# Feed-forward input products: 42 of the groups by seven half-sized products instead of eight

### What is the reference?

```python
D_MODEL, SEQ, DEPTH, D_FF, D_FF_2 = 1024, 512, 2, 2816, 4096

def swiglu(h, w_in, w_out):
    gu = h @ w_in
    a, b = gu[..., :D_FF], gu[..., D_FF:]
    return (jax.nn.silu(a) * b) @ w_out

for l in range(DEPTH):
    x = x + 0.5 * swiglu(rmsnorm(x, norm_ffn1[l]), w_ffn1_in[l], w_ffn1_out[l])
    h = rmsnorm(x, norm_mix[l])
    x = x + mixing_sublayer(h, ...)
    x = x + 0.5 * swiglu(rmsnorm(x, norm_ffn2[l]), w_ffn2_in[l], w_ffn2_out[l])
x = rmsnorm(x, norm_final)
...
x = x + jnp.square(jax.nn.relu(hm @ w_mlp_in)) @ w_mlp_out
```

### Which lines change?

In three feed-forwards (the second of layer 0, both of layer 1) 14 of the 22 input groups are computed by seven products of half-sized blocks: weights in four blocks of 512 rows by 128 columns, the input in four blocks of 512 features by 256 tokens. Four combinations of the input blocks ("forms") are made once for each feed-forward, on ScalarE and VectorE; four sums of weight blocks are made for each group on GpSimd. A product is 12 matmuls of 256 columns. The group runs in four beats, the last two of them interleaved with the beats of the next group; ScalarE copies four partial results out of PSUM and VectorE adds or subtracts three more. All seven products' weights are split. The PSUM banks and load buffers are handed out from pools, with seven of each in those stages. Pieces of a feed-forward have at most 12 hidden tiles, so the squared-ReLU one has three pieces (12, 10, 10) instead of two of 16; its groups stay plain. The preparation of the memory and one table load are moved.

```diff
-HID = 16
+HID = 12
+QUARTER = UNIT // 2
+LEFT, RIGHT = slice(0, S // 2), slice(S // 2, S)
+FORMS = ("difference", "second", "third", "fourth")
+MORE_RAW = 4
+PLAIN_FIRST = {"ffn1_in0": (12, 10), "ffn2_in0": (4, 0), "ffn1_in1": (4, 0), "ffn2_in1": (4, 0), "mlp_in": (6, 5, 5)}
...
 def ffn_pieces(n_hidden):
-    half = (n_hidden // 2 + 1) // 2 * 2
-    return [(0, half), (half, n_hidden - half)]
+    n = -(-n_hidden // HID)
+    out, first = [], 0
+    for i in range(n):
+        count = 2 * -(-((n_hidden - first) // 2) // (n - i))
+        out.append((first, count))
+        first += count
+    return out
+
+
+def by_products(name, piece, n_groups):
+
+    plain_last = 1 if name == "mlp_in" else 2
+    return [PLAIN_FIRST[name][piece] <= i < n_groups - plain_last for i in range(n_groups)]
...
+    def product_beat(self, pieces, products):
+
+        i = self.units()
+        beat = dict(i=i, early=[], slots=[], tail=[], pieces=pieces, products=products, load=None, half=None)
+        self.beats.append(beat)
+        self.inp.through = i + 1
+        self.into = beat["tail"]
+        self.flush()
+        self.item("split_hi", i=i + AHEAD)
+        self.item("split_lo", i=i + AHEAD)
+        if self.hooks:
+            self.hooks.popleft()()
+        for fn in self.timed.pop(i, ()):
+            fn()
+        return beat
+
+    def copy_out(self, st, which, units, bank, tile, half):
+
+        st[which] = self.add("st_copied")
+        self.item("st_copy", st=st, which=which, units=units, bank=bank, tile=tile, half=half)
+
+    def combine(self, st, which, units, bank, tile, half, copied, op):
+
+        st[which] = self.add("st_combined")
+        self.item("st_combine", st=st, which=which, units=units, bank=bank, tile=tile, half=half, copied=copied, op=op)
+
+    def weight_sum(self, st, which):
+
+        st[which] = self.add("st_sum")
+        self.item("st_sum", st=st, which=which)
+
+    def seven_products(self, name, out, finish):
+
+        if not self.many_banks:
+            self.open_banks()
+        self.groups += 1
+        i = self.units()
+        at = self.cursor.get(name, 0)
+        self.cursor[name] = at + 2 * P * UNIT
+        first, second = [self.load(i, name, at + k * P * UNIT, UNIT, self.stage_start) for k in range(2)]
+        st = dict(first=first, second=second, e0=i, out=out)
+        sums = self.bank_over.take(1)
+        plain = self.bank_over.take(1)
+        self.into = self.beats[-2]["tail"]
+        self.weight_sum(st, "t1")
+        self.weight_sum(st, "t2")
+
+        def product(form, at, bank, start, *waits):
+            return dict(form=form, at=at, bank=bank[0], start=start, waits=waits, st=st,
+                        over=self.bank_over.overs(bank) if start else [], version=self.form_at(form))
+
+        def piece(at, src, off, ready, n=QUARTER):
+            return dict(at=at, n=n, src=src, off=off, ready=ready)
+
+        self.product_beat([piece(0, first, 0, None, UNIT)],
+                          [product("left_first", 0, sums, True), product("left_last", QUARTER, plain, True)])
+
+        def after_first(units=self.units()):
+            self.copy_out(st, "m1", units, sums[0], 0, LEFT)
+            self.combine(st, "c11", units, plain[0], 0, LEFT, "m1", "add")
+            self.bank_over[plain] = ("st_combined", st["c11"])
+        self.waiting.append(after_first)
+        if self.left:
+            self.left.popleft()()
+        self.into = self.beats[-1]["tail"]
+        self.weight_sum(st, "t3")
+        self.weight_sum(st, "t4")
+        apart = self.bank_over.take(1)
+        self.product_beat([piece(0, first, 0, "t1"), piece(QUARTER, "t2", 0, "t2")],
+                          [product("difference", 0, apart, True), product("second", QUARTER, sums, False, "m1")])
+
+        def after_second(units=self.units()):
+            self.copy_out(st, "u2", units, sums[0], 1, LEFT)
+        self.waiting.append(after_second)
+
+        def third():
+            self.product_beat([piece(0, second, 0, "t3")], [product("third", 0, sums, False, "u2")])
+
+            def after_third(units=self.units()):
+                self.copy_out(st, "u3", units, sums[0], 1, RIGHT)
+                self.combine(st, "c22", units, apart[0], 1, RIGHT, "u3", "subtract")
+            self.waiting.append(after_third)
+
+        def fourth():
+            first["last"] = second["last"] = self.units()
+            self.product_beat([piece(0, first, QUARTER, "t4"), piece(QUARTER, second, QUARTER, None)],
+                              [product("right_last", 0, sums, False, "u3"), product("fourth", QUARTER, apart, False, "c22")])
+
+            def after_fourth(units=self.units()):
+                self.copy_out(st, "c21", units, sums[0], 0, RIGHT)
+                self.bank_over[sums] = ("st_copied", st["c21"])
+                self.combine(st, "c12", units, apart[0], 1, LEFT, "u2", "subtract")
+                self.bank_over[apart] = ("st_combined", st["c12"])
+                finish(st)
+            self.waiting.append(after_fourth)
+        if self.left:
+            self.left.popleft()()
+        self.left.extend([third, fourth])
...
+        for n, work in enumerate((lambda: values(range(4)), lambda: values(range(4, DT)), lambda: form("difference"),
+                                  lambda: form("second"), lambda: split("difference"), lambda: split("second"),
+                                  lambda: form("third"), lambda: split("third"), lambda: form("fourth"),
+                                  lambda: split("fourth"))):
+            self.after(n + 1, work)
...
+        def sum_of(st, which):
+
+            b11, b21, b12, b22 = [quarter(st[ld], k) for ld in ("first", "second") for k in range(2)]
+            t2 = m["second_sum"][:]
+            return {"t1": (b11, b11, b12), "t2": (t2, b11, b22), "t3": (b12, b12, b22), "t4": (b21, b21, t2)}[which]
...
+            seven = by_products(w_in, piece, len(groups))
+            if any(seven) and not made:
+                made = True
+                self.make_forms()
+            for tiles, by_seven in zip(groups, seven):
+                if not by_seven:
+                    self.gemm(w_in, DT, [tiles], self.inp, evict_in, fresh=tiles is groups[0])
+                    continue
+                j = tiles[0]
+                in_silu = gated and j < n_hidden or not gated and (j // 2) % 2
+                ring = "silu" if in_silu else "tmp"
+                places = (self.silu if in_silu else self.tmp).take_pair()
+                out = dict(ring=ring, b=places[0].b, places=places, overs=[p.over for p in places if p.over])
+                if gated and j < n_hidden:
+                    held[j], held[j + 1] = places
+                    self.seven_products(w_in, out, lambda st, j=j: finish_silu(st, j))
+                else:
+                    self.seven_products(w_in, out, lambda st, j=j: finish_hidden(st, j))
+            assert not self.left
             if last and tables is not None:
...
+            def products(b):
+                i = b["i"]
+                pe.wait_ge(S_["lo_split"], i + 1)
+                for part in b["products"]:
+                    for name, value in part["over"]:
+                        pe.wait_ge(S_[name], value)
+                    for which in part["waits"]:
+                        pe.wait_ge(S_["st_combined" if which == "c22" else "st_copied"], part["st"][which])
+                    if formed.get("form_lo", 0) < part["version"]:
+                        formed["form_lo"] = part["version"]
+                        pe.wait_ge(S_["form_lo"], part["version"])
+                    ps = bank[part["bank"]][:, 0:S // 2]
+                    for k in range(TT):
+                        hi, lo = moving(part["form"], k)
+                        at = slice(part["at"] + k * P, part["at"] + (k + 1) * P)
+                        wh, wl = w_hi[:, i % SPLIT, at], w_lo[:, i % SPLIT, at]
+                        for step, (x, y) in enumerate(((hi, wh), (lo, wh), (hi, wl))):
+                            mm = pe.matmul(ps, y, x, start=part["start"] and k == 0 and step == 0,
+                                           stop=k == TT - 1 and step == 2, skip_group_check=True)
+                mm.then_inc(S_["unit_used"], 1)
...
+            def split_pieces(i):
+                for part in beats[i]["pieces"]:
+                    if part["ready"]:
+                        act.wait_ge(S_["st_sum"], beats[i]["products"][0]["st"][part["ready"]])
+                    else:
+                        act.wait_ge(S_[f"unit_loaded_{part['src']['slot']}"], part["src"]["landed"])
+                    to = slice(part["at"], part["at"] + part["n"])
+                    hi = act.activation(w_hi[:, i % SPLIT, to], source(part), ACT.Copy)
+                hi.then_inc(S_["hi_split"], 1)
...
+                elif kind == "st_sum":
+                    st, which = it["st"], it["which"]
+                    if which == "t1":
```

(151 more changed lines are left out.)

207 lines of the change are left out of this document (155 added, 52 removed).

### What did one profiled run look like?

How to read it: one execution, slowest core, us unless ns; L and a number is a source line. 1 busy time by engine, 2 the same in 40 slices (tenths; PEclk the granted TensorE clock), 3 DMA queues, 4 the chain that set the end, 5 groups by cost and what they waited for, 6 DMA issues and landing times.

```text
span 3124.5 us, 35882 instructions
## 1 busy us (share of the span) xinstructions
PE 3108.5 (99%) x14334; PEld 2531.9 (81%) x14334; DVE 1536.1 (49%) x2472; ACT 1097.2 (35%) x1536; POOL 253.3 (8%) x223
## 2 busy tenths in 40 slices
PE   9999999999999999999999999999999999999998
PEld 7888887788888888888877788888888877888887
DVE  6434436565443444344456555434556555564352
ACT  5323335333322332233344333322456433332222
POOL 0000104102000010000022011000201000110001
PEclk9999999999999999999999999999999999999999
DMA  5333322222433233333222233233332333333332
GB/s 155 95 96 97 131 88 68 75 81 95 140 96 96 91 105 95 101 95 115 95 75 68 69 105 110 95 95 97 105 107 78 97 96 100 101 95 95 101 94 74
DMA packets 95044, 302.01 MB, mean 97 GB/s; under 512 B 11088, under 2 KB 21456, under 8 KB 94300
## 3 DMA queue, kind: packets, MB, share of 16 engines
q1 hardware_dynamic: 94880, 299.73, 30.8%
HBM read 297.54 MB, written 5.29 MB: 97 GB/s over the span
## 4 chain that ended last, share of the span: by engine, by line
PE 99%; DMA 0%; DVE 0%; ACT 0%; issue 0%; SPq 0%; POOL 0%; POOLq 0%; ACTq 0%; DVEq 0%
PE bank L1657 93%; PE score_ps L1483 1%; PE out_ps L1516 1%; PE turn_ps L1494 1%; PE out_ps L1535 1%; PE score_ps L1525 1%; PE score_ps L1557 1%; PE score_ps L1607 0%; PE turn_ps L1503 0%; PE out_ps L1568 0%; PE turn_ps L1432 0%; PE turn_ps L1414 0%; DMA raw<-w_ffn_in 0%; PE out_ps L1595 0%; PE score_ps L1585 0%; DMA rgw<-rg_in 0%
## 5 line engine op out<-in xcount | busy, mean ns | idle before, releaser
L2075 DVE TENSOR_TENSOR w_lo<-raw,w_hi 128x1024 fp32r<-128x1024 f32 (+1 forms) x548 | 674.5, 1231 | 1188.1 <-ACT w_hi L1689 1187.6
L1657 PE MATMUL bank<-in_hi,w_hi 128*128 128x512 f32 x2704 | 1077.5, 398 | 1.0 <-DVE in_lo L2081 1.0
L1657 PE MATMUL bank<-in_hi,w_lo 128*128 128x512 f32 x2704 | 1054.4, 390 | 0.0
L1657 PE MATMUL bank<-in_lo,w_hi 128*128 128x512 f32 x2704 | 1053.7, 390 | 0.0
L1689 ACT ACTIVATE w_hi<-raw 128x1024 fp32r<-128x1024 f32 (+1 forms) x548 | 567.3, 1037 | 1095.7 <-PE bank L1657 1089.0
L1657 PEld LDWEIGHTS bank<-in_hi,w_hi 128*128 128x128 f32 x2704 | 507.9, 188 | 125.5 <-issue 20.9
L1657 PEld LDWEIGHTS bank<-in_hi,w_lo 128*128 128x128 f32 x2704 | 507.5, 188 | 108.2
L1657 PEld LDWEIGHTS bank<-in_lo,w_hi 128*128 128x128 f32 x2704 | 508.2, 188 | 103.5 <-issue 2.4
L1657 PE MATMUL bank<-hid_hi,w_hi 128*128 128x512 f32 x960 | 373.4, 389 | 0.0
L1657 PE MATMUL bank<-hid_lo,w_hi 128*128 128x512 f32 x960 | 373.4, 389 | 0.0
L1657 PE MATMUL bank<-hid_hi,w_lo 128*128 128x512 f32 x960 | 373.4, 389 | 0.0
(11 more groups left out here) (339 smaller groups left out, 2590.0 us busy)
## 6 DMA issues: line engine op xcount, KB each, us to landing
raw<-w_ffn_in SPq DMA_DIRECT2D x175, 512.0 KB, 3.5
raw<-w_mix SPq DMA_DIRECT2D x90, 512.0 KB, 3.5
raw<-w_ffn_out SPq DMA_DIRECT2D x80, 512.0 KB, 3.5
raw<-w_mixb SPq DMA_DIRECT2D x58, 512.0 KB, 3.6
raw<-w_mlp_in SPq DMA_DIRECT2D x32, 512.0 KB, 3.5
raw<-w_mlp_out SPq DMA_DIRECT2D x32, 512.0 KB, 3.5
raw<-w_w_out SPq DMA_DIRECT2D x16, 512.0 KB, 3.5
raw<-w_ffn_out SPq DMA_DIRECT2D x16, 256.0 KB, 2.7
```

The lines of the kernel that those rows point to most:

```text
L1657: mm = pe.matmul(ps, lhs, rhs, start=first and step == 0, stop=last and step == 2, skip_group_check=True)
L2075: dve.tensor_tensor(w_lo[:, i % SPLIT, cut], raw[:, i % RAW, cut], w_hi[:, i % SPLIT, cut].bitcast(F32), ALU.subtract).then_inc(S_["lo_spl ...
```

### How fast was the old version?

| Engine | busy us | share of the span | instructions |
|---|---|---|---|
| TensorE, matmul | 3108.5 | 99% | 14334 |
| TensorE, weight load | 2531.9 | 81% | 14334 |
| VectorE | 1536.1 | 49% | 2472 |
| ScalarE | 1097.2 | 35% | 1536 |
| GpSimd | 253.3 | 8% | 223 |
| DMA queue of the loads | | 30.8% | 94880 packets |

### What was expected?

TensorE was taken to bound the kernel everywhere, busy 99%. Its 34 us saving alone gave 3092 us; with a little over half, about 20 us, remaining after VectorE and GpSimd's cost, predicted 3106 us, range 3088 to 3136.

### What happened to the run time?

The kernel now needs 3.2% more time.

The kernel takes 3224.52 us (median of 4 runs, 3222.21 to 3227.65) against 3125.81 us before: a ratio of 1.0316, 95% interval 1.0302 to 1.0331. It is slower by 98.7 us, outside the range that was given.

What follows compares the result with a forecast made beforehand.

Steps and rivals of the forecast that it cites:

- 84 narrow matmuls take 10.1 us and give back 34 us: TensorE, changed groups: 84 matmuls at 0.120 us make 10.1 us against 10.88; 42 groups give back 34 us, to 3092 us.
- VectorE and GpSimd take turns: Changed groups: a VectorE step with both operands in SBUF takes 0.96 us beside a GpSimd sum, 0.48 us alone.
- a group then takes 10.5 to 11.5 us: Changed groups: taking turns, 7.2 + 5.6 us exceeds 10.1 us, but starts overlap, so 10.5 to 11.5 us a group.
- its case of alternation with the lead used up: Changed groups: if engines alternate and the two-beat lead is gone, 11.5 us a group, kernel about 3151 us; slower had 0.22.
- the two engines' summed work: Changed groups: 7.2 us of VectorE plus 5.6 us of GpSimd sums, together more than TensorE's 10.1 us.
- Splits are two beats ahead, so bursts of six and eight groups absorb some of that.: Bursts of changed groups: the splits' lead absorbs some of the slowdown, leaving about 20 us of the 34 us gain.
- 8.6 of 10.1 us on VectorE: VectorE, changed groups: splits about 4.7 us, three combinations under 0.5 us each, finishing steps on average 2.5 us.
- the rest of the change costs nothing: Three-piece feed-forward only adds eight residual updates and short beats on engines with room; forms are made during plain groups.

### Why was the prediction wrong?

**Main cause.** The kernel became slower because in 33 of the 42 groups TensorE waits for the split weights of one beat (rounded by ScalarE, the rest subtracted by VectorE): 85.5 us of waits in the profile, where before there was 1.0 us, and its clock falls behind the long ones. Two things, about equal, delay that split. The finishing steps of an earlier group stand ahead of it on the in-order queues of ScalarE and VectorE: putting them behind the splits, with all work kept, brought 3224.5 to 3152.9 us. And GpSimd's sums of weight blocks hold up VectorE: leaving them out alone brought 3161.8 us. With both, 3095.8 us, 30 us faster than before the change, but the kernels without the sums compute another output: they show where the time goes and are no faster version.

- *Right: 84 narrow matmuls take 10.1 us and give back 34 us.* Starts are 0.12 us apart, and without the waits a group takes 10.1 us and the kernel 3095.8 us, where 3092 was worked out. The gain is there and is outweighed.
- *Right that VectorE and GpSimd take turns; that a group then takes 10.5 to 11.5 us came out partly by luck.* With the finishing steps out of the way a burst of eight groups (changed groups that follow each other in one piece) takes 100.9 us with a plain one of 10.9 us, so 11.3 us a group, and a burst of six 11.8 us a group. That kernel, at 3152.9 us, lies near the 3151 us that the prediction gave for its case of alternation with the lead used up. The same number of sums in a tile that no product read gave 3152.0 us, so it is the turn and not the wait for the data; and a VectorE step with one operand in PSUM took at most 0.43 us beside a sum and 0.42 without one. But the prediction took the two engines' summed work for the pace, and VectorE was busy for only 75 of those 100.9 us. The time went into late splits and, 14.5 us of it, into matmuls at the lower clock behind them, which the prediction did not have. The Trainium skill, "SBUF — State Buffer", section "Who interferes with whom", calls the ports that the two share an exclusive lock; the trace agrees, with a VectorE split of 512 columns at 0.68 us alone and 1.74 us beside a sum.
- *Wrong: "Splits are two beats ahead, so bursts of six and eight groups absorb some of that."* This is the step that failed. Two beats were 10.9 us before; two of the new ones can be 2.88 + 1.44 = 4.3 us. In that time a group's combination, its scaling by rstd, the gate product and the rounding to `hid_hi` have to run before ScalarE reaches the split: from the end of a group's last beat at 1428.5 us to the split's start at 1434.2 us, 5.7 us, and 2.5 us more until TensorE has it. The prediction added busy times (8.6 of 10.1 us on VectorE) and never laid one round out in the order of the queues. The order costs 71.6 us with sums and 66.1 us without. Nor did the lead absorb the turns once the order was mended: leaving the sums out then still saved 57.2 us, against 62.7 us with the order of the change. The Trainium skill, "TensorE: Matmul & The Clock Gate", lists the queues of ScalarE and VectorE in the table at its head as strictly first in, first out; the trace agrees, the split starting just as `hid_hi` ends, though its own inputs had been ready for 5.6 us.
- *Left out: the clock.* A long wait is paid twice. After TensorE had stood for 3.40 us, the granted clock was 0.50 for the next 5.2 us. Over the six bursts 417 of the 3528 narrow matmuls start 0.213 us apart and not 0.12 (counted from their starts in the trace), 39 us. The sum closes: later starts after waits 95 us, slower matmuls 39 us, together 134 us; less the 34 us that the narrow matmuls save, 100 us; measured 98.7 us.
- *Right but for one point: the rest of the change costs nothing.* The last feed-forward in three pieces and the moved memory preparation leave no trace: with the waits gone the kernel lies 3.8 us above the sum of its matmuls. But the forms (combinations of the input blocks) are not all made during plain groups. The last one of each feed-forward falls into the first changed groups, where its last step takes 2.31 us beside a sum for 1.23 alone, and a wait of 3.4 us follows: 10.2 of the 85.5 us, which moving the finishing steps left as they were and leaving out the sums removed.

Not separated: how much of the order's price lies on ScalarE's queue and how much on VectorE's, since the finishing steps were moved on both. In the round that was laid out, VectorE stood idle for the last 2.16 us before its part of the split, waiting for ScalarE.

### What carries over to other kernels?

When a change makes beats shorter, a lead counted in beats shrinks with them. Lay one round of the new order out on each queue: from the event that allows a step, through all that stands ahead of it there, to the moment when TensorE needs it; engines with a third of their time free can still be late. Take the steps whose result is needed last (finishing an output) off the queue's way, behind those that the next beat needs. Before giving sums to GpSimd to spare VectorE, count them as time of VectorE too, if its steps read two operands from SBUF.

### What did the runs show of the hardware?

- The price of the sums was about the same with more and with less room on VectorE: 62.7 us where it was busy for 62% of a burst (70.92 of 114.3 us), 57.2 us with the order mended, where it was busy for 74% (75.05 of 100.9 us).
- In a kernel with a mean granted clock of 0.983, a single wait of 3.40 us was followed by 5.2 us at a granted clock of 0.50. In all the waits cost 39 us more than their own 95 us.
- Narrow matmuls of 256 columns with a weight load each kept 0.12 us a start over whole bursts, all 672 of a burst of eight groups with no slower one, when nothing was waited for (finishing steps behind the splits, sums left out).
